# An attention block whose query and key splits are cut into parts, each in a slot of its own

### Which function is being tuned?

```python
scores = jnp.einsum('bnqkgd,bnskd->bnkgqs', qb, kwin).astype(jnp.float32) * (HEAD_DIM ** -0.5)
...
logits = jnp.where(mask[None, :, None, None], scores + bias, NEG_INF)
...
m = jnp.maximum(jnp.max(logits, axis=-1), sink_l)
p = jnp.exp(logits - m[..., None])
denom = jnp.sum(p, axis=-1) + jnp.exp(sink_l - m)
o = jnp.einsum('bnkgqs,bnskd->bnqkgd', p, vwin.astype(jnp.float32))
o = o / jnp.transpose(denom, (0, 1, 4, 2, 3))[..., None]
```

### What does the change do?

The query copy and subtraction of a tile are made in four parts of two heads each, and the key copy and subtraction in two parts of one key head each. Relative to the tile's first head, the slots are:

| work | engine | slot before | slots after |
| --- | --- | --- | --- |
| key high | ScalarE | -4 | -7, -6 |
| query high | ScalarE | -5 | -6, -5, -4, -3 |
| key low | GpSimd | -3 | -6, -5 |
| query low | VectorE | -4 | -5, -4, -3, -2 |
| load of the tile | SyncE | -10 | -10 |

The load of the next tile still waits until all low parts of a tile are made. A score product waits only for its own part.

```diff
-FIRST_SLOT = -5
+FIRST_SLOT = -8
...
+Q_PARTS, K_PARTS = 4, N_KV_HEADS
+Q_HEADS = N_HEADS // Q_PARTS
...
-                        sp.wait_ge(q_lo_made, t)
-                        sp.wait_ge(k_lo_made, t)
+                        sp.wait_ge(q_lo_made, Q_PARTS * t)
+                        sp.wait_ge(k_lo_made, K_PARTS * t)
...
-                    pool.wait_ge(k_hi_made, t + 1)
-                    pool.tensor_tensor(k_lo[:, s, :, :keys], k_raw[:, :, :keys], k_hi[:, s, :, :keys].bitcast(F32),
+                    pool.wait_ge(k_hi_made, K_PARTS * t + g + 1)
+                    pool.tensor_tensor(k_lo[:, s, g, :keys], k_raw[:, g, :keys], k_hi[:, s, g, :keys].bitcast(F32),
                                        ALU.subtract).then_inc(k_lo_made, 1)
...
-                    if tile_at(n, -3):
-                        key_low(tile_at(n, -3))
+                    for g in range(K_PARTS):
+                        if tile_at(n, -6 + g):
+                            key_low(tile_at(n, -6 + g), g)
...
-                    if h == 0:
-                        pe.wait_ge(q_lo_made, tile.t + 1)
-                        pe.wait_ge(k_lo_made, tile.t + 1)
+                    if h % Q_HEADS == 0:
+                        pe.wait_ge(q_lo_made, Q_PARTS * tile.t + h // Q_HEADS + 1)
+                    if h % GROUP == 0:
+                        pe.wait_ge(k_lo_made, K_PARTS * tile.t + h // GROUP + 1)
...
-                    dve.wait_ge(q_hi_made, t + 1)
-                    dve.tensor_tensor(q_split[HD:, s, :, :r], q_raw[HD:, :, :r], q_split[HD:, s, :, :r].bitcast(F32),
+                    which = slice(Q_HEADS * part, Q_HEADS * (part + 1))
+                    dve.wait_ge(q_hi_made, Q_PARTS * t + part + 1)
+                    dve.tensor_tensor(q_split[HD:, s, which, :r], q_raw[HD:, which, :r], q_split[HD:, s, which, :r].bitcast(F32),
                                       ALU.subtract).then_inc(q_lo_made, 1)
...
-                    if tile_at(n, -4):
-                        query_low(tile_at(n, -4))
+                    for part in range(Q_PARTS):
+                        if tile_at(n, -5 + part):
+                            query_low(tile_at(n, -5 + part), part)
...
-                    plain_copy(q_split[:, s, :, :r], q_raw[:, :, :r]).then_inc(q_hi_made, 1)
...
+                    which = slice(Q_HEADS * part, Q_HEADS * (part + 1))
+                    plain_copy(q_split[:, s, which, :r], q_raw[:, which, :r]).then_inc(q_hi_made, 1)
...
-                    plain_copy(k_hi[:, s, :, :keys], k_raw[:, :, :keys]).then_inc(k_hi_made, 1)
+                    plain_copy(k_hi[:, s, g, :keys], k_raw[:, g, :keys]).then_inc(k_hi_made, 1)
...
-                    if tile_at(n, -5):
-                        query_high(tile_at(n, -5))
-                    if tile_at(n, -4):
-                        key_high(tile_at(n, -4))
+                    for g in range(K_PARTS):
+                        if tile_at(n, -7 + g):
+                            key_high(tile_at(n, -7 + g), g)
+                    for part in range(Q_PARTS):
+                        if tile_at(n, -6 + part):
+                            query_high(tile_at(n, -6 + part), part)
```

More of the change, by code:

```diff
@@ L756, in store_z, with key_low @@
                     pool.dma_start(four_t[rows, at:at + high], z_high[:, g % 2, high_first:]).then_inc(z_stored[g % 2], 16)
-                def key_low(tile):
+                def key_low(tile, g):
                     s, t, keys = tile.slot, tile.t, tile.keys
-                    pool.wait_ge(k_hi_made, t + 1)
-                    pool.tensor_tensor(k_lo[:, s, :, :keys], k_raw[:, :, :keys], k_hi[:, s, :, :keys].bitcast(F32),
+                    pool.wait_ge(k_hi_made, K_PARTS * t + g + 1)
+                    pool.tensor_tensor(k_lo[:, s, g, :keys], k_raw[:, g, :keys], k_hi[:, s, g, :keys].bitcast(F32),
                                        ALU.subtract).then_inc(k_lo_made, 1)
@@ L944, in probs_low, with query_low @@
                              ).then_inc(p_lo_made, 1)
-                def query_low(tile):
+                def query_low(tile, part):
                     r, s, t = tile.rows, tile.slot, tile.t
-                    dve.wait_ge(q_hi_made, t + 1)
-                    dve.tensor_tensor(q_split[HD:, s, :, :r], q_raw[HD:, :, :r], q_split[HD:, s, :, :r].bitcast(F32),
+                    which = slice(Q_HEADS * part, Q_HEADS * (part + 1))
+                    dve.wait_ge(q_hi_made, Q_PARTS * t + part + 1)
+                    dve.tensor_tensor(q_split[HD:, s, which, :r], q_raw[HD:, which, :r], q_split[HD:, s, which, :r].bitcast(F32),
                                       ALU.subtract).then_inc(q_lo_made, 1)
@@ L1063, in plain_copy, with query_high @@
                     return act.activation(out, in_, ACT.Copy)
-                def query_high(tile):
+                def query_high(tile, part):
                     r, s, t = tile.rows, tile.slot, tile.t
@@ L1069, in query_high, with key_high @@
                         act.wait_ge(scored, N_HEADS * (t - 1))
-                    plain_copy(q_split[:, s, :, :r], q_raw[:, :, :r]).then_inc(q_hi_made, 1)
-                def key_high(tile):
+                    which = slice(Q_HEADS * part, Q_HEADS * (part + 1))
+                    plain_copy(q_split[:, s, which, :r], q_raw[:, which, :r]).then_inc(q_hi_made, 1)
+                def key_high(tile, g):
                     s, t, keys = tile.slot, tile.t, tile.keys
```

### What did one profiled run look like?

The page is one execution under the profiler, slowest core; times in us unless marked ns, Lnnn a source line. Parts: engine busy times, 40 slices in busy tenths (PEclk is TensorE's granted clock), DMA queues, the critical chain, the costliest instruction groups (busy, mean ns, idle before and its releaser), DMA issues. The chain is left out here.

```text
span 3471.9 us, 61036 instructions
## 1 busy us (share of the span) xinstructions
PE 3143.8 (91%) x24484; PEld 3072.0 (88%) x24484; DVE 1696.8 (49%) x3124; ACT 1369.4 (39%) x2323; POOL 758.6 (22%) x524
## 2 busy tenths in 40 slices
PE   6999999788977999956999999999999999999970
PEld 5899999778866888846999999999999999999970
DVE  6100000167855565555555555565555555555537
ACT  6211111167753433402444444444444444444422
POOL 1566200144421232221011110111011110111116
PEclk9999999888988999967999999999999999999995
DMA  3333322355644433324666666666566666666635
GB/s 116 130 132 124 95 73 73 107 115 125 143 125 147 127 112 114 119 76 121 193 188 181 198 193 194 192 180 199 189 198 188 191 191 202 190 178 201 192 91 208
DMA packets 494182, 530.18 MB, mean 153 GB/s; under 512 B 77136, under 2 KB 458976, under 8 KB 490000
## 3 DMA queue, kind: packets, MB, share of 16 engines
q1 hardware_dynamic: 410336, 432.49, 40.6%
q0 software_dynamic: 81328, 86.25, 9.7%
q10 hardware_dynamic: 2304, 8.39, 0.6%
HBM read 440.06 MB, written 86.66 MB: 152 GB/s over the span
## 5 line engine op out<-in xcount | busy, mean ns | idle before, releaser
L2080 DVE TENSOR_TENSOR moe_w_lo<-moe_stage,moe_w_hi 128x2048 fp32r<-128x2048 f32 (+1 forms) x320 | 651.2, 2075 | 332.5 <-ACT moe_w_hi L2023 331.7
L1931 PE MATMUL moe_sums<-moe_x_lo,moe_w_hi 128*128 128x258 f32 x3072 | 756.6, 284 | 0.9 <-DVE moe_x_lo L2096 0.9
L1932 PE MATMUL moe_sums<-moe_x_hi,moe_w_hi 128*128 128x258 f32 x3072 | 752.7, 282 | 0.0
L1931 PEld LDWEIGHTS moe_sums<-moe_x_lo,moe_w_hi 128*128 128x128 f32 x3072 | 583.8, 190 | 1.2 <-DVE moe_x_lo L2096 1.2
L1932 PEld LDWEIGHTS moe_sums<-moe_x_hi,moe_w_hi 128*128 128x128 f32 x3072 | 582.5, 190 | 0.0
L2023 ACT ACTIVATE moe_w_hi<-moe_stage 128x2048 fp32r<-128x2048 f32 (+1 forms) x320 | 539.2, 1731 | 22.5 <-DMA moe_stage<-in_w_e_down 14.0
L1936 PE MATMUL moe_sums<-moe_x_hi,moe_w_lo 128*128 128x258 f32 x3072 | 432.6, 283 | 0.0
L100 PE MATMUL inp_proj<-inp_h_hi,inp_w_lo 128*128 128x344 f32 x1248 | 403.0, 323 | 14.7 <-DVE inp_h_lo L357 11.9
L101 PE MATMUL inp_proj<-inp_h_lo,inp_w_hi 128*128 128x344 f32 x1248 | 402.4, 322 | 0.0
L102 PE MATMUL inp_proj<-inp_h_hi,inp_w_hi 128*128 128x344 f32 x1248 | 401.2, 322 | 0.0
L1936 PEld LDWEIGHTS moe_sums<-moe_x_hi,moe_w_lo 128*128 128x128 f32 x3072 | 395.2, 190 | 0.0
(11 more groups left out here) (220 smaller groups left out, 5788.5 us busy)
## 6 DMA issues: line engine op xcount, KB each, us to landing
moe_stage<-in_w_e_gate SPq DMA_DIRECT2D x96, 1024.0 KB, 5.1
moe_stage<-in_w_e_up SPq DMA_DIRECT2D x96, 1024.0 KB, 7.1
moe_stage<-in_w_e_down SPq DMA_DIRECT2D x128, 768.0 KB, 9.2
u_t<-inp_u_out SPq DMA_DIRECT2D x26, 1032.0 KB, 5.0
mrg_gate<-u_t SPq DMA_DIRECT2D x56, 256.0 KB, 3.2
inp_w_stage<-in_w_in SPq DMA_DIRECT2D x26, 512.0 KB, 6.1
mid_early_fold<-in_seq_dft POOLq DMA_DIRECT2D x24, 350.4 KB, 5.8
inp_x_in<-in_x SPq DMA_DIRECT2D x16, 512.0 KB, 3.4
```

Source lines behind the costliest of these rows:

```text
L1931: pe.matmul(out, w, x_lo[:, k, :], start=first and n == 0, stop=False)
L1932: pe.matmul(out, w, x_hi[:, k, :], start=False, stop=False)
L2080: dve.tensor_tensor(w_lo[:, s, :w], stage[:, s, :w], w_hi[:, s, :w].bitcast(F32), ALU.subtract).then_inc(w_lo_made, 1)
```

### How long did it take before?

| what | value |
| --- | --- |
| median of three runs | 3476.73 us (3470.24 to 3482.84) |
| profiled execution, its own time | 3473.56 us |
| its span in the trace | 3471.9 us |
| mean granted TensorE clock | 0.947 |
| TensorE busy over the span | 3143.8 us, 91% |
| VectorE busy | 1696.8 us, 49% |
| ScalarE busy | 1369.4 us, 39% |
| GpSimd busy | 758.6 us, 22% |
| first and last score product of the attention stage | 676.2 us and 1000.8 us |

### Did it help?

New time over old: 1.0073, so slower.

The kernel after takes 3500.11 us (3494.40 to 3500.76, four runs), the kernel before on the same chip 3473.48 us (3468.98 to 3482.84, four runs). The ratio is 1.0073, with a 95% interval of 1.0054 to 1.0091: slower by 26.6 us. The profiled execution took 3500.76 us; its span is 3499.0 us, its mean granted clock 0.947, as before. The first to the last score product of the attention stage now run from 677.3 to 1030.3 us, 353.0 us against 324.6 us before. This stage holds the whole difference. Within it TensorE is busy for 288.7 us against 287.6 us, at a mean granted clock of 0.90 in both kernels, and idle for 64.3 us against 37.0 us.

The account below looks back on a forecast made before the run. The prediction took the attention stage as bound by TensorE, held up through in-order ScalarE. Load waits of 30 us, less 15 for table pieces and 4 for shorter blocks, gave some 12 us more: 3489 us, between 3460 and 3514.

Parts of the forecast that it names:

- table pieces: Attention stage: Fourier-table pieces, requested by GpSimd behind the key subtraction, would land in time; up to 15 us come back.
- The load against its reader: Attention tiles: about 5 us remain for a load needing 8 to 10 us; ScalarE waits 3 to 4 us.
- What the load costs: Attention stage: TensorE absorbs about 1.5 us of ScalarE's load wait, loses 2 us per tile, 30 us over 15 tiles.
- its allowance: Attention stage: TensorE absorbs about 1.5 us of each load wait, as it did an earlier wait of 1.27 us.
- Shorter blocks of work: ScalarE and VectorE in the attention stage: shorter blocks of work give back perhaps 4 us.
- the extra 0.8 us of ScalarE work per tile: Attention tiles: more and smaller instructions add about 0.8 us of ScalarE work per tile, mostly hidden.
- 30 - 15 - 4: Attention stage: 30 us lost to load waits, less 15 for table pieces and 4 for shorter blocks, some 12 us more.
- The way to the other side: Attention stage: load lands in 7 us, TensorE absorbs the rest, kernel ends at 3460 us; chance of faster 0.24.

### Why was the prediction right in direction and mechanism, and where its sizes were off?

**The main cause.** The kernel became 26.6 us slower because the first copy that reads a tile's load was moved two slots earlier, while the load itself could not start earlier: its single buffer is freed by the last part of the tile before. ScalarE waited 47.5 us for loads over 15 tiles. With a second buffer for queries, keys and values, and all else of the change in place, the kernel took 3462.95 us instead of 3500.11 us, so the tight load costs 37 us.

The attention stage in the profiled execution of each kernel, from the first to the last score product:

| kernel | stage, us | TensorE busy, us | TensorE idle, us | granted clock |
| --- | --- | --- | --- | --- |
| before | 324.6 | 287.6 | 37.0 | 0.90 |
| after | 353.0 | 288.7 | 64.3 | 0.90 |
| after, with a second buffer for the load | 315.6 | 281.9 | 33.7 | 0.92 |
| after, with the parts in the old slots | 329.3 | 285.5 | 43.8 | 0.92 |
| after, with the transpose of the inverted sums one slot later | 338.2 | 291.0 | 47.2 | 0.92 |
| before, with the table pieces asked for three slots earlier | 306.3 | 278.2 | 28.1 | 0.94 |

**The load against its reader.** The prediction said that about 5 us would be left for a load that needs 8 to 10 us, and that ScalarE would wait 3 to 4 us per tile. In the tile of the kernel after whose load started at 877.71 us, 4.8 us were left and the load took 7.3 us. In the 15 tiles with a wait the load took 6.6 to 10.7 us, 7.6 us in the middle one, and the mean wait was 3.2 us. The load was mostly a little quicker than the prediction's bounds, and the wait came out in the range.

The Trainium skill, page "DMA: Bandwidth & Descriptors", section "Rules for kernel authors", advises to issue a DMA early and to wait on its semaphore late. By that rule the two buffers are the cure, and the runs agree: with 19.5 us between one load's start (868.58 us) and its reader (888.13 us) the wait was gone.

**What the load costs: the step that was mis-sized.** The prediction let TensorE absorb 1.5 us of each wait and lose 2 us per tile, 30 us in all. The load cost 37 us. The idle time was forecast well: with the second buffer ScalarE's waits for loads fell by 45.4 us and TensorE's idle time in the stage by 30.6 us, so TensorE absorbed about 1 us of each wait and lost 2 us per tile. The other 7 us are TensorE's busy time, 281.9 us in place of 288.7 us for the same products, at a granted clock of 0.92 in place of 0.90. The prediction had no term for the clock. In the kernel after, a stretch of 3 to 7 us at a granted clock of 0.50 began within 5 us of the load's arrival in eleven of thirteen tiles. These splits rest on one profiled execution of each kernel.

The prediction drew its allowance from a wait at another place in the tile. Here VectorE inverts the sums only behind a subtraction that waits for ScalarE, and TensorE transposes the inverted sums in the same slot, without a slot of slack. With this transpose one slot later the kernel took 3488.08 us, 12 us less, while ScalarE's waits for loads stayed at 43.9 us.

**What the change gives back.** The prediction expected up to 15 us from table pieces that are asked for in time. Its mechanism held: ScalarE's waits for pieces fell from 24.8 to 2.1 us. In size it was low: with the requests three slots earlier in the kernel before, and nothing else changed, the kernel took 3456.07 us against 3475.03 us, 19 us less. Half of that is not waiting: of the 18.3 us by which the stage got shorter, 8.9 us are idle time of TensorE and 9.4 us its busy time, at a granted clock of 0.94 in place of 0.90. Why the clock was higher there was not tested.

**Shorter blocks of work.** The prediction added 4 us to the gain for them and called the extra 0.8 us of ScalarE work per tile mostly hidden. The work came as forecast: ScalarE's copies of the queries took 26.8 us in place of 17.2 us, those of the keys 16.6 us in place of 13.3 us. No gain showed. With the second buffer, which takes only the tight load away, the change gained 12.1 us, and the early requests alone gained 19.0 us, so up to 7 us were lost elsewhere. The ratios to the kernel before (0.9950 to 0.9982 and 0.9930 to 0.9968) overlap, so this loss is open. With all parts made, but left in the old slots, the kernel was 5.7 us slower than before; there VectorE's query parts ran beside GpSimd's key parts and took 52.2 us in place of 29.2 us, so that run does not price the parts as the change places them.

**The sum.** Predicted were 30 - 15 - 4 = 11 us of loss, which the prediction rounded to 12; measured were 26.6 us. The load cost 37 us in place of 30 us, and the rest of the change gave back 12 us in place of 19 us, together 25 us against the 3475.03 us of the kernel before in that series. Within the gain the pieces were taken too low by 4 us and the parts too high, since they added nothing. The time, 3500.11 us, lay inside the range of 3460 to 3514 us, but 11 us above the likeliest value.

**The way to the other side.** A load that lands in 7 us was named as the way to 3460 us, with TensorE absorbing the rest. The load landed in 7.3 us in the tile named above and in 7.6 us in the middle one of 15, and the kernel was slower all the same: TensorE absorbed only about 1 us of 3.2 us.

### What carries over to other kernels?

When work on a single-buffered load is spread over more slots, count the slots between its last reader and its next first reader: that gap is all the load has, and here it shrank from 9.9 us in one tile of the kernel before to 4.8 us in one tile of the kernel after, for a load of 7.3 us. An in-order engine passes such a wait to everything that stands behind it, so look for the consumer with the least slack there; moving it one slot was worth 12 us, a second buffer 37 us. And a DMA request in the queue of a computing engine starts no earlier than the computation ahead of it: moving the requests alone gave 19 us. Look at the busy time beside the idle time too: a fifth of the change in the stage with the second buffer, and half of it with the early requests, was busy time.

### What did the runs show of the hardware that was not expected?

In the kernel before, VectorE's subtraction of a tile's queries and GpSimd's of its keys overlapped in all 14 tiles with 384 keys, and each time one of the two was slow. In nine of these tiles VectorE took 1.22 us and GpSimd 2.7 to 2.8 us, in four GpSimd took 1.9 us and VectorE 2.8 to 3.3 us, and in one they took 1.48 and 2.83 us. VectorE's and GpSimd's timelines show one tile of the first kind:

```profile
841.17 1.22 DVE L949 TENSOR_TENSOR mid_q_split<-mid_q_raw,mid_q_split 64x1024 fp32r<-64x1024 f32 x1
```

```profile
841.42 2.68 POOL L761 TENSOR_TENSOR mid_k_lo<-mid_k_raw,mid_k_hi 128x768 fp32r<-128x768 f32 x1 [11.45 <-ACT mid_k_hi L1063]
```

And one of the second:

```profile
861.53 1.86 POOL L761 TENSOR_TENSOR mid_k_lo<-mid_k_raw,mid_k_hi 128x768 fp32r<-128x768 f32 x1
```

```profile
861.65 2.84 DVE L949 TENSOR_TENSOR mid_q_split<-mid_q_raw,mid_q_split 64x1024 fp32r<-64x1024 f32 x1
```

In the second, VectorE starts 0.12 us after GpSimd and ends 1.1 us after GpSimd's end at 863.39 us, as if nearly all of its own 1.22 us had come only then. With the parts made, but left in the old slots, four query parts took 3.44 us from 860.90 us on, beside two key parts that ran from 861.05 to 863.03 us, and TensorE's next transposes waited 1.41 us. In the kernel after, where the parts stand in different slots, the 64 full query parts took 0.46 us in the mean and at most 0.82 us. That holds only as long as nothing else of GpSimd's falls beside them: with the second buffer two parts took 2.49 and 2.60 us, beside other subtractions of GpSimd.

The Trainium skill, page "SBUF — State Buffer", section "SBUF: two separate sides", states that VectorE and GpSimd share one pair of ports under an exclusive lock, that a VectorE operation with both inputs in SBUF can meet it, and that the one that starts first keeps the pair for its whole instruction. The traces agree with that in the two tiles shown, where the later of the two was slow; the query subtraction has both its inputs in SBUF. Two other tiles are less clear: at 878.36 us VectorE started 0.34 us before GpSimd's key subtraction, while GpSimd was at a DMA request, and took 3.27 us, and at 949.94 us it was the same.
